# Three small reorderings in a decoder layer: a query matrix laid out before a state load, one projection unit ahead of the head norms, and a product that waits for less

## The diff under test

Three things move; no work is added or left out. On VectorE the clearing of `QM` and its eight small copies go from behind the update of the samples' states to ahead of the wait for their load. On TensorE one more projection unit runs ahead of the first head norm's sum. As the later units are taken one after another from a list, each of them moves up by one place, and the last feature-major unit (`gr` 7) stands between the eleventh and the twelfth norm's sums instead of behind the twelfth. The pooled keys' product waits for eleven norms and for all but the last gate, and the waits for the last of each stand behind the first four mixing steps.

```diff
@@ TensorE
             last.then_inc(once("ost_mm"), 1)
-            units(3)
+            units(4)
@@ TensorE
-            pe.wait_ge(sem("hn_ln"), len(HN))
+            pe.wait_ge(sem("hn_ln"), len(HN) - 1)
             pe.wait_ge(sem("z_act"), ALL_ACT)
-            pe.wait_ge(sem("z_dve"), ALL_DVE)
+            pe.wait_ge(sem("z_dve"), ALL_DVE - 1)
             for i in range(TT):
                 last = mm(PS[0:32, 0, 0:256], C("pool", 32 * i, 32 * i + 32), zt[:, i, CK:CK + 256],
                           start=(i == 0), stop=(i == TT - 1))
             last.then_inc(once("ckv_mm"), 1)
             mix_steps(0, 4)
+            pe.wait_ge(sem("hn_ln"), len(HN))
+            pe.wait_ge(sem("z_dve"), ALL_DVE)
             pe.wait_ge(*done("k_norm"))
@@ VectorE
+            step(v.memset(QM, 0.0))
+            for k in range(4):
+                for par in range(2):
+                    r = slice(64 * par, 64 * par + 64)
+                    ins = v.tensor_copy(QM[r, 128 * k + 8 * par:128 * k + 128:17], zf[r, ZQ + k, L:T])
+            ins.then_inc(once("qm"), 1)
             dve.wait_ge(sem("ld_ss"), 64)
...
                 v.tensor_tensor(SS[:, m, s0:s0 + 2], SS[:, m, s0:s0 + 2], VB[g % 2], ALU.add)\
                     .then_inc(sem("ss_done"), 1)
-            step(v.memset(QM, 0.0))
-            for k in range(4):
-                for par in range(2):
-                    r = slice(64 * par, 64 * par + 64)
-                    ins = v.tensor_copy(QM[r, 128 * k + 8 * par:128 * k + 128:17], zf[r, ZQ + k, L:T])
-            ins.then_inc(once("qm"), 1)
             z_silu(0)
             z_silu(1)
```

## The computation

```python
h = rms_norm(x, n1)
z = jnp.einsum('bld,de->ble', h, w_in)              # one projection for all mixers
...
def step(S, inp):                                   # gated linear attention, one chunk (or one sample's token)
    qd, ds, bl = inp
    o = jnp.einsum('bthk,bhkv->bthv', qd, S)
    return S * jnp.exp(bl)[..., None] + ds, o
...
o_gla = (rms_norm(o, gla_ng) * jax.nn.silu(heads(gr, H_A))).reshape(B, L, -1)    # head norm and gate
...
q = rms_norm(heads(nq, H_D), q_ng)
s16 = kv_cmp.reshape(B, n16, CMP_STRIDE, 2, KVH_D, HD_D).sum(axis=2)
cmp = (s16[:, :-1] + s16[:, 1:]) / CMP_BLOCK        # pooled keys and values
kc = rms_norm(cmp[:, :, 0], kc_gain)
...
proj = jnp.einsum('blnc,ncd->blnd', branches, w_branch)
gate = jax.nn.sigmoid(jnp.einsum('bld,de->ble', h, w_gate) + b_gate)
x = x + jnp.einsum('bld,de->ble', jnp.sum(gate * proj, axis=2), w_out)
```

## Baseline

| what | value |
| --- | --- |
| time, median of 3 runs (range) | 1295.21 us (1287.45 to 1296.47) |
| the profiled execution: time, span | 1286.62 us, 1284.8 us |
| TensorE busy | 1209.8 us, 94% of the span |
| VectorE, ScalarE, GpSimd busy | 41%, 35%, 40% |
| mean granted clock of TensorE | 0.974 |
| `upper` of one chunk, ScalarE line 1214 | 1047 ns, mean of 159 |
| `lower` of one chunk, GpSimd line 2233 | 2485 ns, mean of 159 |
| logarithm and exponential of the last head norm, lines 1347 and 1350 | 0.69 and 0.64 us |
| product of the pooled keys, line 896 | 1.89 us for 8 matmuls |
| first mixing step's start, line 872 | 378.72 us |

### Its profile

How to read it: one execution, slowest core, us unless ns; L and a number is a source line. 1 busy time by engine, 2 the same in 40 slices (tenths; PEclk the granted TensorE clock), 3 DMA queues, 4 the chain that set the end, 5 groups by cost and what they waited for, 6 DMA issues and landing times.

```text
span 1284.8 us, 24148 instructions
## 1 busy us (share of the span) xinstructions
PE 1209.8 (94%) x10280; PEld 1137.3 (89%) x10280; DVE 523.8 (41%) x852; ACT 444.5 (35%) x720; POOL 515.9 (40%) x265
## 2 busy tenths in 40 slices
PE   7999979989999879999999878999999999999998
PEld 7998869988989878878887657999999999999997
DVE  4157653571435344556565554643322000222001
ACT  5332231124462214445444333334443111343111
POOL 3384441263137574322223461443444343434340
PEclk9999989989998989999999999999999999999999
DMA  5421101642138696412113592422222222222322
GB/s 204 149 67 34 67 34 51 158 119 66 51 99 212 183 218 135 123 50 67 50 50 132 200 336 88 149 85 97 84 97 92 89 86 94 82 98 82 99 84 81
DMA packets 47688, 139.51 MB, mean 109 GB/s; under 512 B 4471, under 2 KB 16091, under 8 KB 47211
## 3 DMA queue, kind: packets, MB, share of 16 engines
q1 hardware_dynamic: 37234, 100.50, 23.8%
q0 software_dynamic: 10368, 37.75, 10.9%
HBM read 129.98 MB, written 8.49 MB: 108 GB/s over the span
## 4 chain that ended last, share of the span: by engine, by line
PE 61%; issue 14%; DMA 8%; POOL 7%; DVE 7%; ACT 2%; SPq 0%; POOLq 0%; DVEq 0%; ACTq 0%
PE PS L631 31%; PE PS L872 10%; POOL WL L2233 6%; PE PS L683 6%; DMA M<-cache_cmp_kv,idx 6%; PE PS L739 2%; PE PS L1007 1%; PE PS L1036 1%; DMA M<-cache_slc_kv,idx 1%; PE PS L1020 1%; PE PS L678 1%; DVE xT L1692 1%; PE PS L835 1%; DVE M L1740 1%; PE PS L656 1%
## 5 line engine op out<-in xcount | busy, mean ns | idle before, releaser
L2233 POOL TENSOR_TENSOR WL<-M,WH 128x1024 fp32r<-128x1024 f32 x159 | 394.4, 2485 | 663.6 <-ACT WH L1214 663.1
L1214 ACT CAST WH<-M 128x1024 fp32r<-128x1024 f32 x159 | 165.8, 1047 | 273.5 <-DMA M<-weights 273.4
L631 PE MATMUL PS<-hH,WH 128*128 128x260 f32 x1040 | 214.4, 288 | 4.8 <-DVE M L1660 3.7
L631 PE MATMUL PS<-hH,WL 128*128 128x260 f32 x1040 | 211.7, 286 | 0.0
L631 PE MATMUL PS<-hL,WH 128*128 128x260 f32 x1040 | 211.4, 285 | 0.0
L631 PEld LDWEIGHTS PS<-hH,WH 128*128 128x128 f32 x1040 | 163.2, 192 | 8.1 <-issue 7.7
L631 PEld LDWEIGHTS PS<-hH,WL 128*128 128x128 f32 x1040 | 162.6, 191 | 0.0
L631 PEld LDWEIGHTS PS<-hL,WH 128*128 128x128 f32 x1040 | 162.4, 191 | 0.0
L872 PE MATMUL PS<-hH,WH 128*128 128x260 f32 x384 | 113.5, 296 | 2.3 <-ACT tmp L1374 1.4
L872 PE MATMUL PS<-hL,WH 128*128 128x260 f32 x384 | 110.0, 286 | 0.0
L872 PE MATMUL PS<-hH,WL 128*128 128x260 f32 x384 | 109.7, 286 | 0.0
(11 more groups left out here) (393 smaller groups left out, 2228.2 us busy)
## 6 DMA issues: line engine op xcount, KB each, us to landing
M<-weights SPq DMA_DIRECT2D x159, 512.0 KB, 3.3
M<-cache_win_kv POOLq DMA_DIRECT2D x7, 512.0 KB, 6.2
spill<-xT SPq DMA_DIRECT2D x1, 2080.0 KB, 8.4
M<-spill SPq DMA_DIRECT2D x1, 2080.0 KB, 8.9
M<-x_prompt SPq DMA_DIRECT2D x4, 512.0 KB, 5.2
con<-tables SPq DMA_DIRECT2D x1, 1437.5 KB, 12.1
M<-state_gla SPq DMA_DIRECT2D x2, 512.0 KB, 6.9
M<-state_hgrn SPq DMA_DIRECT2D x2, 512.0 KB, 10.5
```

What stands on the lines that cost most here:

```text
L631: last = mm(PS[:, bank + h, 0:HALF], w[:, slot_of(n), k, :], x[:, HALF * h:HALF * h + HALF], start=(start and k == k0 and w is WH and x is ...
L1214: nc.scalar.copy(WH[:, at].rearrange("p k n -> p (k n)"), WR[:, at]).then_inc(sem("w_hi"), 1)
L2233: p.tensor_tensor(WL[:, at].rearrange("p k n -> p (k n)"), WR[:, at], WH[:, at].rearrange("p k n -> p (k n)"), ALU.subtract).then_inc(sem( ...
```

## Timing with the edit

New time over old: 0.9933, so faster.

| | before | after |
| --- | --- | --- |
| time, median (range) | 1290.74 us (1286.52 to 1296.47, 6 runs) | 1280.72 us (1279.76 to 1286.56, 6 runs) |
| profiled execution: time, span | 1286.62 us, 1284.8 us | 1281.19 us, 1279.4 us |
| TensorE busy | 1209.8 us | 1205.8 us |
| mean granted clock | 0.974 | 0.977 |

The ratio is 0.9933, with a 95% interval of 0.9905 to 0.9961: 5 to 12 us less. The profiled execution of before was one of its quickest, so the two profiles differ by only 5.4 us, and 2.8 of these lie ahead of the change: the products of line 779, which stand ahead of every moved instruction, begin at 212.3 us before and 209.5 after.

The account below looks back on a forecast made before the run. The prediction took TensorE to bound the kernel (94% busy). Its terms, 6.5 + 4.4 - 2.7, gave about 8 us off, for 1287 us, with a range of 1279 to 1293.

Parts of the forecast that it names:

- The first gap: TensorE's 3.7 us idle ahead of a projection unit, awaiting the first gate product; closing it and its slow stretch: 6.5 us.
- That part of it is the clock: Behind TensorE's 3.7 us idle, granted clock 0.50 to 0.52 for about 6 us, costing some 2.8 us.
- The second gap: TensorE's 2.8 us wait for the first norm's square; filling it and removing about 1.6 us of slow-clock cost: 4.4 us.
- The new wait behind the norms: TensorE waits about 3 us for ScalarE's first mixing chunk, maybe slow 1 to 2 us after; net loss 2 to 3.
- the old wait of 1.6 us: At the end of the norms, TensorE's 1.6 us wait for the last gate was to go.
- most of this should survive to the end: Later waits on cache gathers hang on ScalarE and GpSimd work that moves up too, keeping most of about 8 us.

## Afterwards

### Why the prediction was right, and where a step of it missed

The main cause of the shorter time is the query matrix, laid out while VectorE waits for the states' load: with that move alone the kernel took 1281.17 us against 1290.17, a ratio of 0.993 (0.9891 to 0.9969), and with the other two parts alone 1291.29 us, a ratio of 1.0002 (0.997 to 1.0034). The forecast was 1287 us, some 8 us off a median of 1295; measured were 1280.72 against 1290.74, 5 to 12 us off by the interval.

**The first gap, forecast at 6.5 us, was right.** VectorE laid the matrix out between the last state update and the gate product that frees the projection unit's bank, and TensorE idled 3.7 us for it. Laid out while VectorE waits for the states, it costs nothing: from the transposes of the samples' history, just ahead of the gap, to the samples' product the trace shows 6.7 us instead of 13.3, both in the changed kernel and with the matrix moved alone.

**That part of it is the clock was right too.** Behind the gap the granted clock was 0.50, that is 1.2 GHz, and the unit took 8.60 us. With the gap filled by 3.62 us of throwaway matmuls and nothing else changed, the unit began right behind them, ran at 1.00 and took 5.96 us, under a DMA share of 0.97. The Trainium skill, "TensorE: Matmul & The Clock Gate", section "What's actually happening", says that "the default state is throttled, and activity releases the throttle"; by that rule work in the gap keeps the clock up, and the trace agrees. How long the clock stays low varies: with the matrix back in its late place and the other two parts changed, a gap of 3.6 us was followed by a unit of 7.50 us, at 0.51 in its first 3 us and 0.93 in the next 3.

**The second gap, forecast at 4.4 us, measured 4.2.** One projection unit of 2.84 us ahead of the first norm's sum covers the wait for its square. From the end of the last `gr` unit ahead of the norms to the end of the last unit or sum, the trace shows 60.8 us (300.9 to 361.7) against 65.0 (310.3 to 375.3). The forecast put the clock's part at 1.6 us and pointed to a stretch of 2.2 us at 0.50, half of which is 1.1; the rest stands in the rows behind it, as the sum and the unit took 2.08 and 3.29 us instead of 0.88 and 2.84.

**The new wait behind the norms, forecast to take back 2.7 us, was there, and took back 3.3.** The forecast had a wait of about 3 us, a slow stretch of 1 to 2 and the old wait of 1.6 us gone. Measured were a wait of 3.0 us and 7.57 us for two mixing steps that took 5.7 before: from the end of the last unit or sum to the end of these steps it is 12.4 us instead of 9.1. At the first continued gather behind them, that is the first that adds cache rows of `cache_cmp_kv` to a buffer, the two parts lead by some 2 us: it comes 112.7 us behind the history's transposes in the changed kernel against 114.8 with the matrix alone. Farther on the traces no longer carry so small a lead. At the first pooled output it is 2.6 us by that pair (157.2 against 159.8), but from the samples' product to that output the kernel before takes 150.7 us and the changed one 150.5, a lead of 0.2, and four kernels that are the kernel before in this part take 150.0 to 153.1. Rounding the chunk earlier removed the wait and put one of 2.0 us for a bank in its place. Putting the full waits back made mixing begin 4.0 us later, the first pooled output 0.3 and the first gather of the selected cache 3.0, at a median of 1283.87 us whose interval overlaps that of the changed kernel.

**The step that missed, as far as the record tells, is that most of this should survive to the end.** For the matrix the repeated times bear it out, with 4 to 14 us less by the interval, though its one trace does not. For the projection unit they show nothing, but leave room for up to 4 us, so the forecast of some 1.7 us net is not excluded by them. What the traces show is a loss in one late stage. From the first gather of the selected cache to the first addition of the MLP the eight traces fall into two groups:

| projection unit | from the first gather to the first MLP addition |
| --- | --- |
| where it was | 285.9 us (kernel before), 286.2 (matrix moved alone), 286.6 (gap filled with 14 throwaway calls), 286.6 (with 8) |
| one earlier | 289.8 us (changed kernel), 289.3 (changed, matrix late), 289.3 (changed, full waits), 289.4 (changed, chunk rounded earlier) |

The start of the gathers and their last issue, here for the changed kernel and for the one with the matrix alone (count, least, median and greatest ns, first and last start):

```profile
L2352 POOL DMA_INDIRECT M<-cache_slc_kv,idx x30: 932/938/1041, 711.3 to 763.2; - x30
```

```profile
L2350 POOL DMA_INDIRECT M<-cache_slc_kv,idx x30: 933/937/1037, 719.5 to 769.0; - x30
```

The difference of some 3 us lies between these gathers: 51.3 to 52.6 us from the first to the last with the unit moved, 48.0 to 49.9 without. Here the delay can go round: TensorE waits for a gather, and GpSimd issues the next four only when TensorE has freed their buffers. TensorE's longest wait for a gather was 2.9 us in each of the four with the unit moved and at most 2.1 in the others, and its mean granted clock over the first 62 us was 0.92 to 0.93 against 0.94 to 0.97. Why a unit moved 400 us earlier starts this is open: the instructions and transfers of the stage are the same, and no run shows what delays that gather. A loss of 3 us is as large as the lead that the two parts brought, which fits their ratio of 1.0002.

So the change is worth what the matrix is worth, 6.6 us by the traces near the edit and 4 to 14 by the times, and nothing was measured for the rest. The forecast sum of 8 holds a net 1.7 us for which no time shows anything; that it came close is in part luck, as the interval of 5 to 12 us cannot tell 6 from 8.

### What to carry to other kernels

Find work on an engine in order that needs nothing from a load, and put it ahead of the wait for that load. It counts when the work behind it frees a buffer that the bounding engine waits for, and more where the wait also drops that engine's clock: here a gap of 3.7 us cost 6.6. A gap closed just ahead of a stage that waits on transfers may only move into that stage: read the lead again behind it, in more than one trace.

### What the runs showed of the hardware that was not expected

VectorE's small copies stood still beside GpSimd. In the kernel before, eight copies of 64 x 8 took 5.65 us. GpSimd's timeline, and the chain of the same microseconds:

```profile
271.00 2.35 POOL L2233 TENSOR_TENSOR WL<-M,WH 128x1024 fp32r<-128x1024 f32 x1 [0.33 <-POOL xT L2292]
273.31 1.26 POOL L2292 TENSOR_TENSOR xT<-xT 128x512 f32<-128x512 f32 x1
```

```profile
271.08 0.04 DVE M L1746
271.12 2.28 issue
273.39 0.04 DVE M L1746
273.43 1.18 issue
```

One copy starts at 271.08 and the chain goes on at 273.39, when GpSimd's subtraction ends, and a second hole ends with GpSimd's next operation. In the kernel after the eight took 1.45 us with GpSimd idle (its timeline has nothing from 226.1 to 244.7). So about 4 of the 5.65 us were this, and the place of the copies mattered twice. By these figures, as an estimate that no run tests, undisturbed copies in their old place would have closed the gap of 3.7 us too. The state additions just ahead, which read two inputs in SBUF, show the same: line 1740 takes 0.69 us with GpSimd idle (at 253.28), and 3.78 us (from 256.39) beside a GpSimd operation of 3.59 us that began at 256.02. The Trainium skill, "GPSIMD Engine Reference", section "Specifications", says that GpSimd's interfaces to SBUF are shared with VectorE, with contention when VectorE reads two inputs or runs in a mode that uses two ports; the trace agrees in that the copies went on only when GpSimd's operation had ended, and no run here shows in which mode the copies ran.

The idle time of 3.0 us ahead of mixing was followed by a mean granted clock of 0.73 and 0.80 in the next two stretches, while idle times of 1.6 us before the pooled keys' product had 1.00 behind them. The products of line 779 began between 209.5 and 217.4 us in eight profiles of kernels that are the same up to there, more scatter than the whole gain near the edit.
